# The first map's row maximum ahead of the preceding step's mix in a two-map attention on VectorE

## The diff under test

`row_max` takes one map at a time. In a step G of a differential pair the order on VectorE was: maximum of map 0 of G, maximum of map 1 of G, output of G-2, mix of G, then any `key`, `query` or `y_lo` work of the step. It is now: maximum of map 0 of G, mix of G-1, maximum of map 1 of G, output of G-2, then that other work. So a mix stands behind the other work of its own step and behind the first maximum of the following step. The other engines' programs are as before.

```diff
-                def row_max(G):
+                def row_max(G, m):
                     w_ = (G % NT + 1) * P
-                    for m in range(2 if is_diff(G) else 1):
-                        i = 2 * (G % 2) + m
-                        dve.wait_ge(s_done[m], count(l, G, m))
-                        v.tensor_reduce(negm[:, i:i + 1], bank[i][:, 0:w_], AX.X, ALU.max,
-                                        negate=True).then_inc(max_ok[m], 1)
+                    i = 2 * (G % 2) + m
+                    dve.wait_ge(s_done[m], count(l, G, m))
+                    v.tensor_reduce(negm[:, i:i + 1], bank[i][:, 0:w_], AX.X, ALU.max,
+                                    negate=True).then_inc(max_ok[m], 1)
...
-                    row_max(G)
+                    row_max(G, 0)
+                    if G and is_diff(G - 1):
+                        mix(G - 1)
+                    if is_diff(G):
+                        row_max(G, 1)
                     last_key = k == 0 and b == EARLY_BODY
                     if last_key:
                         key(b + 1)
...
                     if G >= 2:
                         output(G - 2)
-                    if is_diff(G):
-                        mix(G)
```

## The program it belongs to

```python
def _diff_attention(q, k, v, lam, lam_init, norm_g):
    ...
        s = jnp.einsum('bqhmd,bkhmd->bhmqk', q_blk, k, preferred_element_type=jnp.float32) * scale
        s = s - slopes[None, :, None, None, None] * dist[None, None, None]
        s = jnp.where(dist >= 0, s, NEG_INF)
        p = jax.nn.softmax(s, axis=-1)
        a = (p[:, :, 0] - lam * p[:, :, 1]).astype(v.dtype)
        return jnp.einsum('bhqk,bkhe->bqhe', a, v)
    ...
```

## The kernel as it stood

| | before |
|---|---|
| median of 3 runs | 1911.66 us (1911.31 to 1913.45) |
| the profiled execution | 1907.15 us, span 1905.4 us |
| PE busy | 1866.6 us, 98% of the span |
| DVE busy | 1412.9 us, 74% |
| ACT busy | 741.2 us, 39% |
| row maxima, L1877 | 112 instructions, 278 to 693 ns each |
| mixes, L1898 | 32 instructions, 351 to 751 ns each |

### Its profile

How to read it: one execution, slowest core, us unless ns; L and a number is a source line. 1 busy time by engine, 2 the same in 40 slices (tenths; PEclk the granted TensorE clock), 3 DMA queues, 4 the chain that set the end, 5 groups by cost and what they waited for, 6 DMA issues and landing times.

```text
span 1905.4 us, 25000 instructions
## 1 busy us (share of the span) xinstructions
PE 1866.6 (98%) x9121; PEld 1570.7 (82%) x9121; DVE 1412.9 (74%) x2059; ACT 741.2 (39%) x1114; POOL 215.8 (11%) x247
## 2 busy tenths in 40 slices
PE   7999999999999999999999999999999999999998
PEld 6888888889878888888888888888888888888886
DVE  7887877952666878787897777777536588777778
ACT  5333333435554423333254242333456443424243
POOL 1000000153313000000100000003343220000001
PEclk9999999999999999999999999999999999999999
DMA  6222223245832222222313222223558223222231
GB/s 223 90 110 88 110 88 132 101 127 176 213 93 89 111 88 110 88 110 88 132 70 129 88 110 88 110 110 108 169 144 216 72 71 127 111 88 110 88 110 45
DMA packets 43747, 215.95 MB, mean 113 GB/s; under 512 B 8756, under 2 KB 11252, under 8 KB 20008
## 3 DMA queue, kind: packets, MB, share of 16 engines
q1 hardware_dynamic: 40808, 199.30, 29.6%
q0 software_dynamic: 2880, 15.90, 3.6%
HBM read 197.23 MB, written 17.93 MB: 113 GB/s over the span
## 4 chain that ended last, share of the span: by engine, by line
PE 87%; DVE 6%; issue 2%; ACT 2%; SPq 1%; DMA 1%; POOL 1%; ACTq 0%; DVEq 0%; POOLq 0%
PE psum L997 79%; PE psum L1199 4%; PE psum L1293 1%; DVE res L1518 1%; PE psum L1028 1%; DVE negm L1877 1%; DVE st L1535 1%; PE psum L1283 1%; SPq L445 1%; ACT psum L902 1%; PE psum L1271 1%; DVE xlo L1474 0%; DMA gbc<-in_gb_col 0%; DVE wlam L1894 0%; PE psum L1393 0%
## 5 line engine op out<-in xcount | busy, mean ns | idle before, releaser
L997 PE MATMUL psum<-xhi,whiA 128*128 128x512 f32 (+1 forms) x768 | 286.7, 373 | 5.1 <-DVE xlo L1474 5.1
L997 PE MATMUL psum<-xlo,whiA 128*128 128x512 f32 (+1 forms) x768 | 285.2, 371 | 0.0
L997 PE MATMUL psum<-xhi,wloA 128*128 128x512 f32 (+1 forms) x768 | 285.2, 371 | 0.0
L997 PE MATMUL psum<-xhi,whiB 128*128 128x512 f32 x704 | 274.1, 389 | 0.0
L997 PE MATMUL psum<-xlo,whiB 128*128 128x512 f32 x704 | 274.0, 389 | 0.0
L997 PE MATMUL psum<-xhi,wloB 128*128 128x512 f32 x704 | 274.0, 389 | 0.0
L997 PE MATMUL psum<-whiD,hl 128*128 128x512 f32 x768 | 264.1, 390 | 2.0 <-DVE wloD L1451 2.0
L782 ACT ACTIVATE s<-psum 128x512 f32<-128x512 f32 x40 | 23.9, 598 | 540.7 <-PE psum L997 540.7
L1629 DVE SCALAR_TENSOR_TENSOR res<-psum,res 128x1024 f32<-128x1024 f32 x120 | 146.6, 1222 | 82.2 <-PE psum L997 82.1
L1629 DVE SCALAR_TENSOR_TENSOR nat<-psum,nat 128x1024 f32<-128x1024 f32 x144 | 175.8, 1221 | 26.3 <-PE psum L997 26.3
L997 PEld LDWEIGHTS psum<-xhi,whiA 128*128 128x128 f32 x768 | 144.6, 188 | 32.7 <-DVE xlo L1474 6.0
(11 more groups left out here) (217 smaller groups left out, 3518.9 us busy)
## 6 DMA issues: line engine op xcount, KB each, us to landing
rawA<-in_a_w SPq DMA_DIRECT2D x62, 1024.0 KB, 6.3
rawB<-in_b_w SPq DMA_DIRECT2D x54, 1024.0 KB, 4.8
rawD<-in_d_w SPq DMA_DIRECT2D x46, 1024.0 KB, 4.8
stacks<-hl SPq DMA_DIRECT2D x192, 64.0 KB, 1.7
whiD<-stacks POOLq DMA_DIRECT2D x10, 768.0 KB, 6.0
wloD<-stacks POOLq DMA_DIRECT2D x10, 768.0 KB, 5.8
gbr<-in_gb_row SPq DMA_DIRECT2D x6, 1024.0 KB, 8.4
stacks<-wloD SPq DMA_DIRECT2D x48, 64.0 KB, 1.7
```

The lines of the kernel that those rows point to most:

```text
L997: ins = t_.matmul(out_, a_, b_, start=(start and k == 1), stop=(stop and k == n), skip_group_check=check)
```

## Expected

TensorE was taken to bound the kernel where the change acts. Ring 8 us plus splits 3 us minus 2 us given back made 9 us more, 1920.5 us, with a range of 1911.0 to 1928.0 us.

## Timing with the edit

Run time went up by 0.55%.

The changed kernel takes 1922.18 us (median of 6 runs, 1920.72 to 1923.80) against 1911.61 us before (6 runs), a ratio of 1.0055 with a 95% interval of 1.0043 to 1.0066: 10.6 us slower. The prediction was 1920.5 us.

The account below looks back on a forecast made before the run.

Parts of the forecast that it names:

- the ring: In differential pairs, mix to next mix through turn of P, scores and first maximum: 3.2 us, 8 us over 32 steps.
- VectorE's wait of 0.71 us for the exponentials: VectorE in the differential pairs: a maximum would fill this 0.71 us, off the path while TensorE has other work.
- the step one narrower: Differential step one size below 384 columns: to lose a little more than the about 0.4 us there.
- the two other widths: The remaining two step widths of the differential pairs: to lose about nothing.
- The splits ahead of the mix: First differential pair of each layer: key and query split ahead of a mix, about 0.8 us each, 3 us in four places.
- the 2 us given back: Second differential pairs: earlier second maxima free ScalarE earlier, removing perhaps 2 us of TensorE's idle time.
- The rival: Differential pairs: ring fits inside TensorE's work, earlier exponentials cut its idle time, about 1908 us; chance of faster 0.13.

## Looking back

### Why the prediction was nearly right in its time, and where its terms were not

**The cause.** The kernel became 10.6 us slower because the mix of a differential step now ends later than TensorE wants it. TensorE's turn of P waited for a mix twice and 0.6 us before the change, and 24 times and 12.1 us after. With TensorE's clock held at full in the second pairs of both kernels, by matmuls in their largest idle gaps whose results nothing uses, the old order took 1908.0 us and the new one 1918.8 us, which is again 10.7 us. An order with the mix late only in the twelve steps of a layer that have no key, query or `y_lo` split took, its gap filled too, 1915.2 us. (A split divides a result into a high and a low part; `y_lo` is that of the output projection's input.) So the ring is about two thirds of the loss (7.1 us). The rest (3.6 us, the difference of the two medians) comes from the four steps a layer whose mix stands behind a split as well as behind the next first maximum; with the changed kernel's mixes put ahead of that maximum, but still behind the splits, a first pair lost 1.54 us instead of 2.48, so the two do not simply add up.

**The ring: right, a little over-sized.** The prediction said that a ring would close: mix, turn of P, three matmuls of other work, next scores, first maximum, next mix. It put the interval ahead of a turn 384 columns wide at 3.2 us by adding 1.39, 0.64, 1.05 and 0.15 us. The trace after shows 3.27 us, against 2.87 us before, and the same pieces: 1.45 us from the turn to the end of the next first map's scores, 0.61 us of maximum, 1.12 us of mix and 0.09 us between them. VectorE's wait of 0.71 us for the exponentials, which the prediction saw filled by a maximum, is gone as it said; in its place VectorE waits 0.88 us for the scores. It said that the step one narrower would lose a little more: it went from 2.25 to 2.82 us. It said that the two other widths would lose about nothing. In the first pairs the widest got shorter instead, from 3.31 to 2.98 us: TensorE had waited there before (its weight load 0.42 us for ScalarE's copy of the turned P), and now the second exponential starts 0.57 us behind the preceding turn instead of 1.12 us, so that the copy is ready in time. Predicted for all 32 steps were 8 us; with the order late in 24 of them and the clock held, the turns of P show 6.9 us.

**The splits ahead of the mix: right for key and query, missed for the second pair.** In the first differential pair of each layer a key and a query split came to stand ahead of a mix. The prediction gave them 3 us in four places. The trace of the changed kernel shows the turn of the fifth step waiting 0.45 us for its mix, which stood behind the query split at 497.44:

```profile
497.44 0.75 DVE L1784 SCALAR_TENSOR_TENSOR hl<-psum,qscale,hl 128x512 fp32r<-128x512 f32 x1 [1.54 <-ACT hl L834]
498.11 0.41 DVE L1876 TENSOR_REDUCE negm<-psum 128x1 f32<-128x256 f32 x1
498.44 0.15 DVE L1891 RECIPROCAL rinv<-rsum 128x2 f32<-128x2 f32 x1
...
499.35 0.33 PE L1283 MATMUL psum<-ident,s 128*128 128x128 f32 x1 [0.45 <-DVE s L1897]
```

Putting these mixes back to their old place took 1.2 us from each first pair, 2.4 us in all, where 3 were predicted. That the same happens behind the `y_lo` splits of the second pair the prediction did not name.

**The step that failed: the 2 us given back.** The prediction said that earlier second maxima would free ScalarE and remove 2 us of TensorE's idle time in the second pairs. TensorE's waits for the `y_lo` results did shrink, by 3.2 us over the kernel. But the first mix of the pair was now behind those same `y_lo` splits, which wait for ScalarE, and the idle time came back in front of its turn, 1.64 us in layer 0 and 1.75 in layer 1. In the changed kernel:

```profile
532.93 0.69 DVE L1838 TENSOR_TENSOR xlo<-psum,xhi 128x512 fp32r<-128x512 f32 x1 [1.34 <-ACT xhi L916]
533.54 0.41 DVE L1876 TENSOR_REDUCE negm<-psum 128x1 f32<-128x256 f32 x1
533.87 0.15 DVE L1891 RECIPROCAL rinv<-rsum 128x2 f32<-128x2 f32 x1
...
534.78 0.33 PE L1283 MATMUL psum<-ident,s 128*128 128x128 f32 x1 [1.64 <-DVE s L1897]
```

With the clock held, late mixes in the first two steps of the second pair cost 0.65 us a layer more than mixes at their old place. So where the prediction had -2 us, these steps gave +1.3 us; the miss was partly offset by the ring's 8 against 6.9 us and by 3 against 2.4 us. That the predicted 9 us lie near the measured 10.6 us is in part luck, as errors of opposite sign stand in the sum. The additions of the output projection ahead of a late mix (0.69 us each) were not named in the prediction; they are inside the ring's measured share.

**The rival.** The other side was that the ring fits inside TensorE's own work and that the time falls to about 1908 us. It does not fit: for a turn 256 columns wide the old order has 2.25 us from one turn to the next, and the ring takes 2.82 us.

**The clock.** The prediction said nothing of it. In the profiled execution after, TensorE runs at 0.50 of full clock (1.2 instead of 2.4 GHz) for some 6.8 us in each second pair, which costs about 1.4 us there. In layer 0 it fell at 535.6 us, 0.8 us behind the end of an idle stretch of 1.64 us and ahead of another of 1.26 us; the profiled execution before had 1.00 over a gap of 2.41 us. By the distances between turns of P the changed kernel loses 13.4 us between the two profiled executions, and 10.5 us with its gaps filled. It is tempting to put this 2.9 us down to the change, and wrong: the kernel with the old order in the four steps with splits, which keeps that old gap, fell to half clock in both layers, and the kernel before, with its gap filled, fell from 1911.7 to 1908.0 us, as much as the changed kernel gained by filling (1922.2 to 1918.8 us). The half clock burdens both orders alike in the medians, and these runs show no share of the change in it. That the kernel before falls to half clock in its slower executions is inferred from their mean clocks and from what filling does; no profiled execution of it shows the fall. The Trainium skill, TensorE: Matmul & The Clock Gate, says in Part 1 that the clock has just two such levels, set by how busy the engine has been of late, and that where it changes varies from run to run of the same kernel. The traces agree: 1.00 and 0.50 here, and mean clocks from 0.994 to 0.999 among the runs of one kernel.

### What to carry to other kernels

Before moving an instruction behind one that waits for another engine, walk the new ring once through all engines, add its pieces, and compare with the work of the engine that bounds the stage, step by step: a ring of 2.82 us against 2.25 us of work costs the difference in each such step. Ask also how much lead the moved work had: in the old order a mix ended 1.9 us ahead of its turn in the first step of four and 0.2 us ahead in the third, so a small delay was enough. Look at what else shares the program slot (splits, additions), for these stand ahead of the moved instruction too. And where a tuned TensorE stage has one gap of 2 us, compare several executions' clocks before blaming a change for a half clock, and consider filling the gap: twenty matmuls of 128 columns a layer, their results used by nothing, made the kernel before 3.6 us faster.

### What the hardware showed that was not expected

Filling the largest gap of the second differential pair (2.41 us in layer 0, 2.5 us in layer 1) with matmuls whose results nothing uses took the kernel before from 1911.67 to 1908.03 us (ratio 0.9981, 0.9971 to 0.9991), and narrowed its range from 5.9 us (19 runs) to 2.9 us (10 runs).

The clock can fall behind much shorter idle stretches than that: in the changed kernel it fell behind one of 1.64 us, and with the old order it fell over a gap of 2.40 us in one profiled execution and did not fall over one of 2.41 us in another.

Transposes held the clock as well as matmuls did: with 13 and 10 transposes in the gaps of the changed kernel the clock was 1.00 through both second pairs of the profiled execution, with mean clocks of 0.997 to 0.999 in four runs (0.995 to 0.997 unfilled), and the time 1919.42 against 1918.76 us. The Trainium skill, TensorE: Matmul & The Clock Gate, says in its part on transposes that they do not count as busy in the same way and the full clock does not engage for them. With these fp32 transposes, between other matmuls and with the clock already at full, it kept; that differs from the sentence. Whether a long stretch of transposes alone would keep the clock, or raise it, no run here shows, and the trace records them as MATMUL, so it does not show in which mode they ran.
